# A depthwise convolution moved from VectorE to PE, with its LayerNorm spread over the prefix tiles

**Profile.** The page is one execution under the profiler, slowest core; times in us unless marked ns, Lnnn a source line. Parts: engine busy times, 40 slices in busy tenths (PEclk is TensorE's granted clock), DMA queues, the critical chain, the costliest instruction groups (busy, mean ns, idle before and its releaser), DMA issues.

```text
span 530.2 us, 9715 instructions; the slowest of 8 cores (522.3 to 530.2 us)
## 1 busy us (share of the span) xinstructions
PE 462.3 (87%) x2962; PEld 420.3 (79%) x2962; DVE 405.8 (77%) x620; ACT 271.9 (51%) x463; POOL 50.7 (10%) x43
## 2 busy tenths in 40 slices
PE   1719979998699999999987987899999999999991
PEld 0419979997598988888977766799999999999990
DVE  1787799968988799999994485688667776876537
ACT  1306759443457467666656725543635354353514
POOL 0002000000231131322300001200000000000003
PEclk9999988787677688889989999999999999999997
DMA  8999877562466556653323871399769977886302
GB/s 215 328 315 336 274 213 239 176 222 81 139 220 205 166 188 199 197 160 119 120 82 119 302 234 61 89 333 321 259 219 297 312 247 238 273 276 212 107 0 80
DMA packets 30148, 108.32 MB, mean 204 GB/s; under 512 B 3457, under 2 KB 4114, under 8 KB 29842
## 3 DMA queue, kind: packets, MB, share of 16 engines
q1 hardware_dynamic: 29106, 104.04, 60.5%
q10 hardware_dynamic: 992, 3.67, 2.0%
HBM read 106.64 MB, written 1.05 MB: 203 GB/s over the span
## 4 chain that ended last, share of the span: by engine, by line
PE 58%; DVE 16%; issue 13%; ACT 5%; DMA 4%; DVEq 1%; ACTq 1%; POOLq 0%; POOL 0%; SPq 0%
PE bank L1699 22%; PE bank L1348 9%; PE bank L1349 8%; PE bank L1350 8%; DMA ada<-ada 4%; DVE conv L1114 4%; DVE lo L865 2%; PE bank L1524 2%; PE bank L1434 2%; PE bank L1611 1%; DVE acc L882 1%; DVE e_ka L1158 1%; PE bank L1511 1%; PE bank L1363 1%; DVE e_la L1130 1%
## 5 line engine op out<-in xcount | busy, mean ns | idle before, releaser
L865 DVE TENSOR_TENSOR lo<-raw,hi 128x1024 fp32r<-128x1024 f32 x123 | 149.1, 1230 | 52.6 <-ACT hi L560 52.6
L560 ACT ACTIVATE hi<-raw 128x1024 fp32r<-128x1024 f32 x123 | 126.9, 1050 | 61.3 <-PE bank L1350 47.1
L1699 PE MATMUL bank<-h_hi,hi 128*128 128x256 f32 x352 | 98.4, 280 | 4.0 <-POOL h_lo L546 2.3
L1699 PE MATMUL bank<-h_hi,lo 128*128 128x256 f32 x352 | 98.0, 278 | 0.0
L1699 PE MATMUL bank<-h_lo,hi 128*128 128x256 f32 x352 | 97.9, 278 | 0.0
L1699 PEld LDWEIGHTS bank<-h_hi,hi 128*128 128x128 f32 x352 | 66.1, 188 | 5.7 <-issue 4.5
L1699 PEld LDWEIGHTS bank<-h_lo,hi 128*128 128x128 f32 x352 | 66.6, 189 | 0.9
L1699 PEld LDWEIGHTS bank<-h_hi,lo 128*128 128x128 f32 x352 | 66.2, 188 | 0.0
L1038 DVE SCALAR_TENSOR_TENSOR pacc<-ada_sb,cact,pacc 128x1024 f32<-128x1024 f32 x42 | 53.9, 1282 | 10.9 <-DMA ada_sb<-ada 9.7
L1114 DVE SCALAR_TENSOR_TENSOR conv<-u,vecs_sb,conv 128x256 f32<-128x256 f32 x120 | 56.5, 521 | 0.0
L1348 PE MATMUL bank<-h_hi,hi 128*128 128x256 f32 (+1 forms) x136 | 43.0, 316 | 3.5 <-DVE lo L865 3.3
(11 more groups left out here) (230 smaller groups left out, 970.6 us busy)
## 6 DMA issues: line engine op xcount, KB each, us to landing
ada_sb<-ada SPq DMA_DIRECT2D x48, 512.0 KB, 5.4
raw<-wfi SPq DMA_DIRECT2D x44, 512.0 KB, 4.9
raw<-wfo SPq DMA_DIRECT2D x22, 512.0 KB, 4.7
raw<-win SPq DMA_DIRECT2D x21, 512.0 KB, 5.9
ada<-ada SPq DMA_DIRECT2D x16, 512.0 KB, 6.6
raw<-xt SPq DMA_DIRECT2D x14, 512.0 KB, 4.1
raw<-xn SPq DMA_DIRECT2D x14, 512.0 KB, 4.2
raw<-wout SPq DMA_DIRECT2D x8, 512.0 KB, 3.8
```

Source lines behind the costliest of these rows:

```text
L560: act.activation(hi[:, n % SPLIT], raw[:, n % RAW], ACT.Copy).then_inc(split_hi, 1)
L865: dve.tensor_tensor(lo[:, n % SPLIT], raw[:, n % RAW], hi[:, n % SPLIT].bitcast(F32), ALU.subtract).then_inc(split_lo, 1)
L1699: ins = pe.matmul(bank[f % 3][:, o:o + OWN], w_part[:, s, c], h_part[:, k], start=o == k == n == 0, stop=k == KD - 1 and n == 2, skip_grou ...
```

**Starting point.**

| what | us |
|---|---|
| time, median of 3 runs | 533.71 (529.63 to 559.72) |
| the profiled execution's time | 531.74 |
| its span on the profiled core, the slowest | 530.2 |
| spans of the eight cores | 522.3 to 530.2 |
| busy: PE, VectorE (DVE), ScalarE (ACT), GpSimd (POOL) | 462.3, 405.8, 271.9, 50.7 |
| VectorE on the convolution's taps, 120 and 4 operations | 56.5 and 3.6 |
| in the stretch 200 to 250 us: PE, VectorE, ScalarE busy | 47.19, 49.60, 34.81 |
| in the stretch 330 to 530 us: PE, VectorE, ScalarE busy | 186.55, 138.84, 88.36 |

**Reference program.**

```python
h = rms_norm(x, g_mix[l]) * (1.0 + sc1) + sh1
proj = h @ w_in[l]
cv, cg, q, k, v, og, a_low = jnp.split(proj, split_pts, axis=-1)

u = cv * jax.nn.sigmoid(cg)
u = causal_depthwise_conv(u, conv_w[l], conv_b[l])      # 31 taps, 512 channels
y_conv = jax.nn.silu(layer_norm(u, ln_g[l], ln_b[l]))   # over the 512 channels
...
o = gla_chunked(qh, kh, vh, ah)                         # gated linear attention, 4 heads
o = rms_norm(o, gla_norm_g[l]).reshape(b_sz, t_len, D_GLA_V)
y_gla = o * jax.nn.silu(og)

mix = jnp.concatenate([y_conv, y_gla], axis=-1) @ w_out[l]
x = x + gt1 * mix
...                                                     # then a SwiGLU FFN (2816 wide) and a last modulated norm
```

**Change tried.** The convolution is computed by PE. For each of the four channel tiles, u (128 channels x 287 columns) is written to DRAM and read back four times, shifted by 0, 1, 2 and 3 columns, so that the 128 partitions hold four shifts of 32 channels, in four parts. A matmul of 128 rows (four shifts of 32 channels) x 32 columns then sums four taps of 32 channels; eight of them, with the data read 4 columns further on each time, sum all 31 taps (the 32nd is zero), and four parts fill the four blocks of 32 partitions of the output: 32 matmuls a channel tile, 128 in all. Their weights, 512 KB a channel tile with the taps on diagonals, are made on the host. Two channel tiles are convolved beside the own projections (after v0 and v2), two in the prefix tiles 2 and 3. ScalarE adds the bias as it takes the sums out of PSUM. The LayerNorm's steps stand in the prefix tiles 5 to 13, its last one (yc_lo) behind the prefix. The diff, cut to its core:

```diff
@@ -102,12 +102,20 @@
          + [(PLACE[f"dn{f}"] + 3 + RAW, s) for f in sorted(BESIDE_FFN) for s in BESIDE_FFN[f]])
 SUMS = [s for _, s in FREED]
 
+GROUPS, PARTS = 8, 4
+SHIFTS = 4
+STEP = P // SHIFTS
+CONV_AFTER = {"v0": 0, "v2": 1}
+CONV_TILE = {1: 2, 2: 3}
+CONV_NORM = {5: -1, 8: 0, 10: 1, 13: 2}
+ROWS_OUT = {14: 0, 16: 1, 18: 2, 20: 3}
+ROWS_BACK = {15: 0, 17: 1, 23: 2, 25: 3}
 WV_AFTER = ["xn3", "xn5", "xn7", "xn9"]
 WV_PART = KD // len(WV_AFTER)
...
@@ -298,20 +312,20 @@
         later = r_kn.restart().put("later_sb", [P])
         upto = r_kn.put("upto_sb", [P])
 
-        r_u = Region(CT * (TH + OWN) * 4)
-        u = r_u.put("u", [CT, TH])
+        r_u = Region(CT * (TH + 1 + OWN) * 4)
+        u = r_u.put("u", [CT, TH + 1])
         conv = r_u.put("conv", [CT, OWN])
+        csq = r_u.restart().put("csq", [CT, OWN])
         x1 = r_u.restart().put("x1", [NCH, D])
         r_m = Region((len(LEVELS) + 1) * NM)
         masks = r_m.put("masks_sb", [(len(LEVELS) + 1) * NM], U8)
         la_lo = r_m.restart().put("la_lo", [2, DK], F32R)
         sog = r_m.restart().put("sog", [CT, OWN])
 
-        r_s = Region(2 * OWN * 4 + 4 * HALO * 4)
+        r_s = Region(2 * OWN * 4)
         xrs = r_s.put("xrs", [TH])
         la_hi = r_s.restart().put("la_hi", [2, DK], F32R)
-        csq = r_s.restart().put("csq01", [2, OWN])
-        csq = [csq[:, 0], csq[:, 1]] + [r_xo.restart(j * OWN * 4).put(f"csq{j + 2}", [OWN])[:] for j in range(2)]
+        csq = [csq[:, j] for j in range(CT)]
         g_tmp = nc.alloc_sbuf_tensor_at("g_tmp", [P, A * C], F32, offset=base + r_g.base + 5 * A * C * 4)
         assert Region.end <= room, (Region.end, room)
 
...
@@ -469,6 +484,28 @@
                     before = SUMS[s - 2]
                     ada_v.wait(sp, f"{before[0]}{before[1]}")
                 sp.dma_start(ada[:, s % 2], d_ada[2 + LATE.index(m), k]).then_inc(ada_in[s % 2], 16)
+
+            def rows_away(j):
+
+                proj_v.wait(sp, f"cv{j}")
+                zero_p.wait(sp, "u")
+                sp.dma_start(d_u[j], u[:, j]).then_inc(rows_out, 16)
+
+            def rows_again(j):
+
+                b = j // 2
+                if j == 0:
+                    wk_v.wait(sp, f"lo{KD - 1}")
+                    cb_p.wait(sp, "cb")
+                elif j == 2:
+                    gl_p.wait(sp, f"lev{L[-1]}")
+                else:
+                    conv_p.wait(sp, f"c{j - 1}")
+                sp.dma_start(cw[b][:].rearrange("p a m -> p (a m)"), d_cw[j]).then_inc(rows_back[b], 16)
+                sp.wait_ge(rows_out, 16 * (j + 1))
+                for s in range(SHIFTS):
+                    sp.dma_start(u4[b][s * STEP:(s + 1) * STEP], d_u[j].rearrange("(q c) t -> c q t", q=PARTS)[:, :, s:s + TH - 2]
+                                 ).then_inc(rows_back[b], 16)
 
             sp.dma_start(vecs[:], d_vecs).then_inc(vecs_in, 16)
             sp.dma_start(xo[:], d_xo).then_inc(xo_in, 16)
...
@@ -495,8 +532,14 @@
             following = 2
             for n in range(RAW, len(STREAM)):
                 stream(STREAM[n])
+                if n in ROWS_OUT:
+                    rows_away(ROWS_OUT[n])
+                if n in ROWS_BACK:
+                    rows_again(ROWS_BACK[n])
                 if STREAM[n] in WV_AFTER:
                     gl_p.wait(sp, f"lev{L[-1]}")
+                    if STREAM[n] != WV_AFTER[0]:
+                        conv_p.wait(sp, f"c{CT - 1}")
                     part = WV_AFTER.index(STREAM[n])
                     k = slice(part * WV_PART, (part + 1) * WV_PART)
                     sp.dma_start(wv[:, k], d_wv[:, k]).then_inc(wv_in, 16)
...
@@ -676,12 +720,21 @@
 
             beside = {2: lambda: fold(0, 4), 3: lambda: (own_gate(), fold(4, KD)), 5: lambda: (own_queries(), own_decays()),
                       8: lambda: own_levels(0), 10: lambda: own_levels(1), 12: own_kn}
+
+            def conv_out(j):
+
+                b = bank[6 if j < 2 else 3]
+                conv_p.wait(act, f"c{j}")
+                conv_a.done(act.activation(conv[:, j], b[:, j % 2 * OWN:(j % 2 + 1) * OWN], ACT.Identity, bias=vec("conv_b", j)), f"c{j}")
+
             for n, name in enumerate(FIRST):
                 if STREAM[n + AHEAD] in FIRST + ["xt0"]:
                     first_part(STREAM[n + AHEAD])
                 evacuate(name)
                 if n in beside:
                     beside[n]()
+                if n and FIRST[n - 1] in CONV_AFTER:
+                    conv_out(CONV_AFTER[FIRST[n - 1]])
             for n in range(NCH):
                 evacuate(f"vn{n}")
 
...
@@ -721,6 +774,10 @@
                 earlier_rstd(0, part)
             for i in range(PT + LAG):
                 j = i - 1
+                if i - 1 in CONV_TILE:
+                    conv_out(CONV_TILE[i - 1])
+                if i in (9, 12):
+                    conv_norm((9, 12).index(i))
                 if i == 2:
                     gl_p.wait(act, f"lev{L[-1]}")
                     act.dma_start(gt1[:], d_rows[0]).then_inc(row_in[0], 16)
...
@@ -787,14 +845,11 @@
             for k in range(KD):
                 s_a.done(act.activation(mt[:, k], bank[2][:, 0:DK], ACT.Copy, scale=mods["m_sh1"][:, k:k + 1]), f"t{k}")
             first_part("wo0")
-            conv_norm(0)
             first_part("wo1")
             own_gate_out(2)
             first_part("wo2")
             s_p.wait(act, "kv")
             s_a.done(act.activation(state0[:], bank[2][:, 0:KT * DV].rearrange("p (f v) -> p f v", f=KT), ACT.Copy), "s")
-            conv_norm(1)
-            conv_norm(2)
             first_part("wo3")
             ln_v.wait(act, f"lo{CT - 1}")
             act.dma_start(x1[:], d_xown.rearrange("n p d -> p n d")).then_inc(xown_in, 16)
...
@@ -1067,9 +1122,7 @@
             def conv_norm(step):
                 if step == -1:
 
-                    dve.wait_ge(ep_r, PT)
-                    for j in range(CT):
-                        conv_v.wait(dve, f"{j}t{TAPS - 1}")
+                    conv_a.wait(dve, f"c{CT - 1}")
                     for to, of, name in ((csq[0], (conv[:, 0], conv[:, 1]), "c01"), (csq[1], (conv[:, 2], conv[:, 3]), "c23"),
                                          (crs[:], (csq[0], csq[1]), "sum")):
                         if name == "sum":
...
@@ -1080,12 +1133,13 @@
                     for j in range(CT):
                         ln_v.done(dve.scalar_tensor_tensor(conv[:, j], bank[3][:, 0:OWN], -1.0 / DC, conv[:, j],
                                                            ALU.mult, ALU.add), f"d{j}")
+                elif step == 1:
                     for to, of, name in ((csq[0], csq[1], "q01"), (csq[2], csq[3], "q23"), (csq[0], csq[2], "squares")):
                         ln_a.wait(dve, f"q{CT - 1}")
                         if name == "squares":
                             ln_v.wait(dve, "q23")
                         ln_v.done(dve.tensor_tensor(to, to, of, ALU.add), name)
-                elif step == 1:
+                elif step == 2:
                     ln_a.wait(dve, "rstd")
                     for j in range(CT):
                         ln_v.wait(dve, f"d{j}")
...
@@ -1128,23 +1169,14 @@
                     dve.wait_ge(ep_gl, i - 1)
                 e_g.wait(dve, "abs", i)
                 ev_g.done(dve.tensor_scalar(gate, bank[i % 2][:, 0:DK], 0.0, 1.0 / GATE_TAU, ALU.min, ALU.mult), "min")
-                some_convolution(0)
                 e_g.wait(dve, "ln", i)
                 ev_g.wait(dve, "min", i)
                 ev_g.done(dve.scalar_tensor_tensor(gate, e_tmp[:], -1.0 / GATE_TAU, gate, ALU.mult, ALU.add), "la")
-
-            def some_convolution(place):
-
-                convolve(some_convolution.done, CONV_STEPS[place])
-                some_convolution.done += CONV_STEPS[place]
-            some_convolution.done = 0
 
             for i in range(PT + LAG):
                 j = i - 1
                 if 2 <= i <= PT:
                     earlier_gate(j)
-                if i > 1:
-                    some_convolution(1)
                 if i + 1 < PT:
                     second_part(f"xt{i + 1}")
                 if i < PT:
...
@@ -1188,28 +1216,26 @@
                         through(dve, f"xn{j - 2}")
                     dve.scalar_tensor_tensor(e_lo[:, j % 2], e_dec[:, j % 2], e_rstd[:, j:j + 1], e_hi[:, j % 2].bitcast(F32),
                                              ALU.mult, ALU.subtract).then_inc(ev_lo, 1)
-                if i == PT - 2:
+                if i == 6:
                     second_gain()
-            convolve(some_convolution.done, TAPS * CT)
-            conv_norm(-1)
+                if i in CONV_NORM:
+                    conv_norm(CONV_NORM[i])
 
 
             through(dve, f"xn{PT - 1}")
             for k in range(KD):
                 s_a.wait(dve, f"t{k}")
                 s_v.done(dve.scalar_tensor_tensor(mt[:, k], m_bank[k], mods["gain1"][:, k:k + 1], mt[:, k], ALU.mult, ALU.add), f"mt{k}")
-            conv_norm(0)
```

(63 more changed lines are left out.)

**Forecast.** The prediction took VectorE to bound the prefix tiles, with PE waiting on it. Its terms, -13 -5 -5 +7.5 +4 = -11.5 us beside 533.7, gave 522 us, between 507 and 536.

**After the run.** The edit cost 3.1% of the run time.

The changed kernel takes 548.71 us (median of 4 runs, 545.14 to 550.69) beside 533.61 us for the kernel before; the ratio is 1.031 (95% interval 1.019 to 1.042). The forecast was 522 us.

What follows compares the result with a forecast made beforehand.

Steps and rivals of the forecast that it cites:

- 4, 7.5 and nothing: Added product time: +4 us beside the own projections (half hidden), +7.5 us for two channel tiles in the loop; nothing further.
- PE's idle time of 1.1 us a tile is gained, -13 us, and the clock gives -5: Twelve prefix tiles with convolution: PE's idling some 1.1 us a tile gained, -13 us; higher PE clock perhaps another -5.
- a term put at nothing: the LayerNorm in the loop: Prefix tiles: the forecast sum has no cost for LayerNorm steps there, only -5 us for its leaving the path behind.
- Behind the tiles -5 us: Behind the prefix tiles: LayerNorm leaves the path, PE's 2.77 us wait for yc_lo and VectorE's sums fall away, -5 us.
- 15 us of products, 3.8 us a channel tile: Convolution on PE: products for different array columns start 0.06 us apart; 64 halves a channel tile, 3.8 us each, 15 in all.
- Two beside the own projections, half hidden, +4: Two channel tiles' products beside the own projections, half taken as hidden, +4 us; five MB more transfers should fit.
- The strongest way to the other side: Convolution on PE: four column groups do not overlap, products take 55 us or more, kernel about 560 us; slower given 0.15.
- 55 us for products in line: Convolution on PE: 128 plain f32 products alone in line would cost 55 us or more; one with 128 weight columns 0.81.

**Why the prediction was wrong.**

The forecast was -11.5 us; the measured change is +15 us. The main cause is that the convolution on PE and the way it was placed cost more than the relief of VectorE is worth. The relief is 16.8 us: the kernel before without 30 of its 31 taps took 515.5 us. Two placements cost 12.4 us: with the second channel tile moved from ahead of the attention levels into prefix tile 1, and the LayerNorm put back behind the tiles, the changed kernel took 536.3 us instead of 548.7. The other 20.8 us (536.3 - 515.5) are what is left of the change, the convolution's products and fetches with what waits for them, and they alone exceed the relief.

By stages (medians over the cores), and beside the kernel without the taps, the changed kernel is 10.5 us longer ahead of the prefix tiles, 11.1 us in tiles 0 to 4 and 9.8 us in tiles 4 to 13. For these three the forecast had added 4, 7.5 and nothing.

- **"PE's idle time of 1.1 us a tile is gained, -13 us, and the clock gives -5": the first half right, but lost in the change; the second not seen.** Leaving the taps out alone gave 16.8 us. By the medians over the cores tiles 0 to 13 became 12.4 us shorter, and the nine tile steps from 4 to 13 went from 82.6 to 73.5 us, 1.0 us each. On core 0 PE's idle time in these nine steps fell from 10.5 to 2.0 us, with a granted clock of 0.98 in both kernels, so that a higher clock gave nothing there. In the changed kernel the same stretch takes 83.3 us.
- **The step that failed most was a term put at nothing: the LayerNorm in the loop.** The prediction counted its leaving the tail (-5 us) and gave it no price in the tiles. With it put back behind the tiles, tiles 4 to 13 take 72.8 us: it costs 10.5 us there and saves 3.1 behind, and the kernel took 543.3 us. Its operations are short, 0.4 to 0.7 us each, and VectorE had time free; but some of them stand on PE and ScalarE between a tile's gate product and the activations that wait for it, in the chain that sets the tile's length. The largest piece is one step, 12.4 us beside 8.0, in which ScalarE stands in its program's order on a LayerNorm step of VectorE (2.96 us) while the gate waits behind it.
- **"Behind the tiles -5 us": right in size**, 5.9 us, of which 3.1 come from the LayerNorm's leaving it. Without the taps, and with the LayerNorm left there, that stretch also became 2.1 us shorter.
- **"15 us of products, 3.8 us a channel tile": right in mechanism; the size held only where the clock was high.** Four column blocks overlap: a half product takes 0.057 us beside 0.215 us alone, 3.8 times as fast, both at a granted clock of 1.00. A channel tile took 3.66 us at that clock, 4.41 us at 0.81, and 5.3 to 6.5 us where the granted clock of its stretch was 0.55 to 0.69; the four together took 20.4 us on the slowest core. The Trainium skill, "TensorE: Matmul & The Clock Gate", section "Part 3: Packing small matmuls — row/col tiling", gives 2.38 times for three column tiles. This trace agrees that column tiles overlap, with 3.8 times for four. With 28 of a tile's 32 products left out, a variant of the changed kernel took 11.0 us less (542.4 instead of 553.4).
- **"Two beside the own projections, half hidden, +4": the other step that failed.** That stretch cost 12.2 us. PE's time was priced and the transfers were taken to fit. But the second channel tile uses the first one's buffer, so 1.1 MB can be fetched only when the first one's products are done, ahead of the attention levels that stand behind it in PE's order. In the changed kernel SyncE waits 14.6 us for that, the modulation weights come 15.6 us late (11.0 of it in the issue, the rest in a slower transfer), and VectorE idles 14.7 us. With ScalarE issuing that fetch instead, SyncE was free, but the kernel took 553.4 us: the fetch then shared DMA engines that were 95% busy with all the other transfers, PE waited 13.9 us, and ScalarE stood 24.5 us on the sums with its splits for VectorE behind them. With that channel tile moved into prefix tile 1, tile 0 came 7.8 us earlier and the kernel took 542.0 us. The Trainium skill, "DMA: Bandwidth & Descriptors", section "Issuing engines are not separate DMA queues", says that transfers of all issuing engines run on the same 16 DMA engines. The run with ScalarE's fetch agrees, with the engines at 0.95 to 0.98 and 243 to 254 GB/s.
- **The strongest way to the other side** was that the column groups do not overlap, at 560 us. They do; the kernel became slower for the other reasons. Its 55 us for products in line are 128 times 0.43 us, the distance of two starts, and not 128 times the 0.81 us named beside it, which is one product's own duration.

How the 20.8 us divide between products, fetches and what else waits for them is settled in part only. They lie mainly in tiles 0 to 4 (15.3 us by the medians, for three channel tiles). In the variant whose fetch ScalarE issued, with two channel tiles in that stretch, 6.9 us went with 28 of the 32 products; 5.2 us more than in the kernel without the taps stayed, with PE still waiting 2.70 us for a fetch. A buffer of its own for the second channel tile ahead of the levels, which would take away the wait and leave the tile in its place, was not run.

**What to carry to other kernels.**

Work that is moved to an idle engine costs what it displaces in the chain, not what it keeps the engine busy: before a step is spread over a loop, look at which activation or matmul waits behind it on its new place. When a fetch must wait for a buffer, ask what stands behind that wait in the issuing engine's order, and whether the buffer's second use can be moved to where nothing depends on it; another issuing engine did not help here, where the DMA engines were full and the new issuer had work of its own behind the wait. Price the relief by a run with the work left out: it was 16.8 us here, and a replacement has to cost less than that in all its parts.

**What was not expected of the hardware.**

The same 128 x 32 products take 3.66, 4.41 or 6.10 us a channel tile, at a granted clock of 1.00, 0.81 and 0.59 in their stretch; the slow one followed 3.20 us of idle PE. And beside full DMA engines (0.95) the fetch of 512 KB and four times 142 KB landed slowly: ScalarE issued its five transfers between 106.03 and 110.08 us, and ScalarE had to wait until 130.99 us for the sums of the products that need them.
